# Products of the zero tile in TensorE's pauses: the first block of a two-block kernel

**Profile.** The page is one execution under the profiler, slowest core; times in us unless marked ns, Lnnn a source line. Parts: engine busy times, 40 slices in busy tenths (PEclk is TensorE's granted clock), DMA queues, the critical chain, the costliest instruction groups (busy, mean ns, idle before and its releaser), DMA issues.

```text
span 1920.4 us, 25424 instructions
## 1 busy us (share of the span) xinstructions
PE 1807.7 (94%) x10198; PEld 1389.2 (72%) x10198; DVE 946.0 (49%) x1185; ACT 727.2 (38%) x943; POOL 42.2 (2%) x55
## 2 busy tenths in 40 slices
PE   8957799999999999999968999989999999999997
PEld 8845544544544468888947888878888999888886
DVE  5474211111111167566565665766656564575665
ACT  4442111111111154345443443564435445453444
POOL 2000000000000000000000000000000000300000
PEclk9978799999999999999959999999999999999999
DMA  8523689999999965555503555535555544545561
GB/s 274 159 88 136 280 345 422 422 422 422 422 422 421 422 204 186 194 179 166 176 23 104 173 179 195 191 124 190 188 184 169 185 156 152 176 170 189 183 197 55
DMA packets 191809, 429.41 MB, mean 224 GB/s; under 512 B 7796, under 2 KB 146132, under 8 KB 167168
## 3 DMA queue, kind: packets, MB, share of 16 engines
q1 hardware_dynamic: 187952, 418.41, 59.8%
q0 software_dynamic: 3792, 10.08, 1.9%
HBM read 426.62 MB, written 1.84 MB: 223 GB/s over the span
## 4 chain that ended last, share of the span: by engine, by line
PE 80%; DMA 7%; DVE 7%; ACT 4%; issue 1%; SPq 0%; DVEq 0%; POOL 0%; ACTq 0%
PE pw L487 57%; PE acc L487 22%; DMA mring<-in_w_eu 7%; DVE wl L1555 1%; ACT arena L1295 1%; PE pw L777 1%; DVE x L1977 0%; DMA raw<-in_w_in 0%; ACT sm L1287 0%; ACT wh L1110 0%; ACT arena L1362 0%; DVE scr L1989 0%; ACT L1140 0%; DVE scr L2045 0%; ACT arena L1381 0%
## 5 line engine op out<-in xcount | busy, mean ns | idle before, releaser
L487 PE MATMUL pw<-aa,wh 128*128 128x512 f32 (+1 forms) x2512 | 701.1, 349 | 8.2 <-DVE aa L1583 7.4
L487 PE MATMUL pw<-aa,wl 128*128 128x256 f32 x1960 | 552.2, 282 | 0.0
L1555 DVE TENSOR_TENSOR wl<-raw,wh 128x2048 fp32r<-128x2048 f32 x205 | 463.5, 2298 | 169.3 <-ACT wh L1110 168.0
L487 PEld LDWEIGHTS pw<-aa,wh 128*128 128x128 f32 x2512 | 438.6, 190 | 75.2 <-DVE wl L1555 7.9
L1110 ACT ACTIVATE wh<-raw 128x2048 fp32r<-128x2048 f32 x205 | 381.1, 1905 | 35.3 <-DMA raw<-in_w_in 17.7
L487 PEld LDWEIGHTS pw<-aa,wl 128*128 128x128 f32 x1960 | 372.8, 190 | 1.5
L487 PE MATMUL acc<-wh,aa 128*128 128x512 f32 x1088 | 350.4, 396 | 12.5 <-DVE aa L1581 4.0
L487 PE MATMUL pw<-mring,arena 128*64 128x512 f32 x1536 | 338.3, 595 | 6.6 <-DMA mring<-in_w_eu 5.9
L487 PEld LDWEIGHTS pw<-mring,arena 128*64 128x64 f32 x1536 | 108.5, 137 | 209.7 <-issue 206.2
L487 PEld LDWEIGHTS acc<-wh,aa 128*128 128x128 f32 x1088 | 206.4, 190 | 60.5 <-DVE aa L1581 4.5
L487 PE MATMUL acc<-wl,aa 128*128 128x512 f32 x544 | 213.8, 393 | 0.0
(11 more groups left out here) (388 smaller groups left out, 1306.8 us busy)
## 6 DMA issues: line engine op xcount, KB each, us to landing
raw<-in_ffn_w_in SPq DMA_DIRECT2D x88, 1024.0 KB, 5.1
mring<-in_w_eg SPq DMA_DIRECT2D x64, 1024.0 KB, 16.2
mring<-in_w_eu SPq DMA_DIRECT2D x64, 1024.0 KB, 18.1
mring<-in_w_ed SPq DMA_DIRECT2D x64, 1024.0 KB, 16.9
raw<-in_ffn_w_out SPq DMA_DIRECT2D x44, 1024.0 KB, 4.9
raw<-in_odd_w_in SPq DMA_DIRECT2D x24, 1024.0 KB, 5.3
raw<-in_w_in SPq DMA_DIRECT2D x12, 1024.0 KB, 12.9
raw<-in_even_w_in SPq DMA_DIRECT2D x11, 1024.0 KB, 5.4
```

Of the source, the lines that this page charges most:

```text
L487: return pe.matmul(out, lhs, rhs, start=start, stop=stop, skip_group_check=True)
L1555: dve.tensor_tensor(wl[:, u % RING, :], raw[:, u % RING, :], wh[:, u % RING, :].bitcast(F32), ALU.subtract).then_inc(sig(f"{ep}_lo"), 1)
```

**Old kernel.**

| what | value |
|---|---|
| median of 3 runs | 1922.31 us (1920.97 to 1923.35) |
| the profiled execution, its own time | 1922.47 us |
| its span | 1920.4 us |
| TensorE busy | 1807.7 us (94%) |
| mean granted clock of TensorE over the span | 0.966 |
| chain that ended last, by engine | PE 80%, DMA 7%, DVE 7%, ACT 4% |
| TensorE's pause before the first projection | 5.32 us, to 15.35 us |
| TensorE's pause before the first head's output of the attention | 3.31 us, to 142.19 us |

**Reference program.**

```python
h = rmsnorm(x, norm1_g[l])
proj = h @ w_in[l]                                   # 1024 -> 3072
y_m = mlstm_group(c, vm, z, ...)                     # 4 heads of 128
y_d = diff_attention(qd, kd, vd, lam, rel_bias)      # 4 heads: a = p[:, 0] - lam * p[:, 1]
y_d = rmsnorm(y_d, da_norm_g[l], SUBLN_EPS) * (1.0 - lam_init)
x = x + jnp.concatenate([y_m, y_d], axis=-1) @ w_out[l]
h2 = rmsnorm(x, norm2_g[l])
x = x + hier_moe(h2, w_rg[l], b_rg[l], w_re[l], b_re[l], w_eg[l], w_eu[l], w_ed[l])
```

**Modification.**

`keep_clock(n, bank)`, n products of the zero tile, moves ahead of TensorE's first use, and is called in six more places: 20 products before the first projection, 36 before the mLSTM's heads are turned, 24 behind that, 10 behind the third head's logits, 32 before the tokens are turned for the router, and 30 behind the router's products. They write to banks of PSUM that hold nothing wanted at that time. No wait is added or taken away.

```diff
+            def keep_clock(n, bank):
+
+                for _ in range(n):
+                    zero(bank)
+
             w.more("zr")
-            for _ in range(18):
-                zero(pw[:, 3, :])
+            keep_clock(18, pw[:, 3, :])
             w.more("consts", 16)
...
+            keep_clock(20, acc[:, 3, :])
             project(0)
             project(1)
...
             diff_logits(0)
             diff_logits(1)
+            keep_clock(36, acc[:, 3, :])
             turn_heads(ob, acc[:, 0:2, :])
+            keep_clock(24, acc[:, 3, :])
             for h in range(2, NH):
                 diff_logits(h)
+                if h == 2:
+                    keep_clock(10, acc[:, 3, :])
                 diff_out(w, mm, pe, h - 2)
...
             pe.wait_ge(sig("a_used"), NA + RING)
+            keep_clock(32, pw[:, 3, :])
             turn_tokens(lambda t, c: h2[:, t, c, :], "h2_ready", 2)
...
             last.then_inc(sig("psum_for_dve"), 1)
 
+            keep_clock(30, pw[:, 3, :])
             w.more("masks")
...
-            def keep_clock(n, bank):
-
-                for _ in range(n):
-                    zero(bank)
```

**Forecast.** In the first 220 us TensorE's pauses drop the clock to 0.50, so work behind them, mostly on the chain of waits, starts at half speed. Gains of 2.4, 0.9, 2.1, 1.4, 0.4, 1.1 and 2.1 sum to 10.4 us: 1912 us, range 1907 to 1917.

**Outcome.** New time over old: 0.9964, so close to no change.

Eight runs of the changed kernel took 1915.42 to 1920.33 us, median 1917.04 us. The kernel before, with five more runs beside them, took 1920.97 to 1926.55 us over its eight, median 1925.3 us. The ratio is 0.9964, with a 95% interval of 0.9953 to 0.9975: 6.9 us faster (4.8 to 9.0) when it is applied to the 1922.31 us of before. The forecast was 10.4 us and 1912 us, in a range that ends at 1917.

What follows compares the result with a forecast made beforehand.

Steps and rivals of the forecast that it cites:

- The batches fit their pauses: All six batches: 4.2, 7.6, 5.0, 2.1, 6.7 and 6.3 us, each shorter than its pause, delaying nothing if the clock begins full.
- the 1 us allowed for: Behind the router's narrow products: the clock falls there, and the 30 zero products behind them may lose 1 us.
- The router's stretch gives 5.0 us: From token turn to gather, at full clock: turn gains 1.4 us, router's end 0.4, mask products 1.1, gather 2.1.
- The first projection gives 2.4 us: First projection, at half clock from 15.3 to about 20.6 us: full clock gains 2.4 us, limited by VectorE's feeding.
- The attention gives 3.0 us: Attention: turning the heads gains 0.9 us; the logits with the first head's output gain 2.1 us.
- The 2.1 us for the next head's output and logits: Attention: logits of 1.66 us and the like-sized work of the first head's output gain 2.1 us together.
- All behind the experts starts earlier and keeps it: Experts' stage and all behind: weights stream only as TensorE frees slots, so these start 10.4 us earlier and keep it.

**Why the prediction was wrong.**

The change made the kernel faster, by 6.9 us (4.8 to 9.0), where 10.4 us were forecast. The measured median, 1917.04 us, lies just above the forecast range of 1907 to 1917 us. The main cause of what was gained is the granted clock at the end of TensorE's two pauses around the router: with the products of the zero tile in these two alone the kernel took 1919.02 us where the kernel before, beside it, took 1923.21 us, by the ratio 4.6 us less (0.9976, 0.9965 to 0.9987), and the stretch from the end of the output projection to the first expert product fell from 34.97 to 30.05 us. With only 8 products in either pause, so that TensorE idled for another 5.92 us before the tokens' turn, the clock was at 0.50 again, the stretch took 34.93 us, and nothing was gained (ratio 1.0000).

Two terms of the forecast failed. The first projection and the attention were priced by TensorE's slow products (the projection with a small allowance for VectorE's feeding), and each gave about half of its price, 2.6 us less in all, because TensorE waited for the next unit's weights in the one and for VectorE's softmax in the other. From the 10.4 us of the forecast to the 7.39 us by which the first expert product came earlier in the pair of traces, the sum is: first projection 1.15 us short, attention 1.46 short, router 0.13 short, mLSTM 1.11 longer, output projection 0.84 shorter, the last two not in the forecast. The output projection took between 28.16 and 29.16 us over the eight traces, one each of the kernels run here, and 28.41 in one where nothing ahead of it was changed; so most of its 0.84 us can't be put down to the change.

Point by point:

- *The batches fit their pauses.* Five of six did. A zero product took 0.235 us (36 in 8.46 us), not 0.21. The 30 behind the router began at half clock, as the prediction said they might: the clock had fallen while the router's 36-column products ran. They took 8.43 us, and the products of the masks started 0.46 us behind VectorE's last step (206.70 to 207.16 us) where before it was 0.11 us. That cost 0.35 us of the 1 us allowed for.
- *The router's stretch gives 5.0 us.* It gave 4.87 us: the turn of the tokens 1.5 (forecast 1.4), the router's end 0.3 (0.4), the masks with the clearing of four banks behind them 1.7 (1.1), the gather 1.5 (2.1).
- *The first projection gives 2.4 us.* This step failed: the twelve units ended 1.25 us earlier. At full clock TensorE is through with its first unit at 21.4 us and then waits for the second, whose low part VectorE ends at 22.07 us. The forecast priced the slow products and did not look at when the next unit's weights are ready; before, the slow clock hid them. In three traces with the head's batch the units ended at the same distance from that low part, 80.6 us. In a fourth, of the change with four more zero products in the mLSTM, the weights had landed earlier, the low part was ready at 19.68 us, TensorE did not wait, and 2.38 us came off.
- *The attention gives 3.0 us.* This step failed too: 1.54 us. The turn of the heads gave the 0.9 us that were forecast. The 2.1 us for the next head's output and logits were priced as if TensorE were alone; but VectorE works at another head's softmax meanwhile, and the only wait there was to win back was VectorE's own. From VectorE's first step behind the turn of the heads to the third head's softmax it took 11.40 us before (130.84 to 142.24 us) and 11.42 us after, though the logits of that stretch fell from 1.66 to 0.93 us. The wait that was won back came later. The timeline of VectorE before shows it, 0.83 us ahead of the fourth head's softmax:

```profile
145.39 0.75 DVE L1778 SCALAR_TENSOR_TENSOR scr<-arena,sm 128x128 f32<-128x128 f32 x2
146.97 1.02 DVE L1755 SCALAR_TENSOR_TENSOR arena<-pw,gb 128x256 f32<-128x256 f32 x2 [0.83 <-PE pw L487]
```

and in the kernel after 0.15 us are left of it:

```profile
144.39 0.75 DVE L1784 SCALAR_TENSOR_TENSOR scr<-arena,sm 128x128 f32<-128x128 f32 x2
145.29 1.02 DVE L1761 SCALAR_TENSOR_TENSOR arena<-pw,gb 128x256 f32<-128x256 f32 x2 [0.15 <-DVE scr L1784]
```

So 0.68 us came off where 2.1 were forecast. The later heads fell back to half clock, as was said, and were not counted.

- *All behind the experts starts earlier and keeps it.* This held only in part. The first expert product started 7.39 us earlier, the second model 6.67 us, the end 4.4 us in this pair of traces. The experts' stage, in whose last part TensorE waits five times for the weights' transfers (5.9 us in all before, 6.6 after), took 469.75 to 471.20 us over eight traces, and the pair lies within that spread. The 0.72 us that the pair lost there stand in the first of these waits, 0.59 us before and 1.31 after; it was 0.27 to 1.31 us over the eight. In the second model, which the change doesn't touch, the pair lost 2.27 us, 1.6 of them in the last stage, from the last low part of weights (1886.17 and 1880.20 us) on, where the clock dips. Window from 1880 to 1900 us, before and then after:

```profile
1880.00:1900.00 20.00, 18.00 (x88) 14.88 (x87) 13.12 (x18) 10.59 (x19) 0.55 (x1) 1.00 0.16 59
```

```profile
1880.00:1900.00 20.00, 18.00 (x78) 14.64 (x77) 9.52 (x12) 7.35 (x13) 0.00 (x0) 0.91 0.00 0
```

Over the eight traces the second model took 1228.2 to 1229.1 us in the four without full batches at the router, and 1230.0 to 1231.0 us in the four with them, so the two groups don't overlap. But the places of the loss differ: in two traces it lies for the most part in the last stage, and these two alone have the dip there; in the two others all or most of it had come within the first 276 us of the second model (1.7 and 1.4 us). And the ratio of the runs, 6.9 us with an interval of 2.1 us to either side, allows for a loss of 2 us as well as for none. Whether a start some microseconds earlier costs there as a rule, or by chance, stays open.

- What the prediction left out: the mLSTM. It took 1.11 us longer in the profiled execution, which ate most of the head's 1.25 us. The change doesn't bring this each time: with the head's batch it took 13.56 and 13.57 us in two traces, 14.66 and 14.79 us in two others. Without that batch it took 13.55 to 13.68 us in all four, so whether the batch makes the longer form likelier stays open.

The sum by the runs agrees: without the router's batches 3.1 us came off, with them alone 4.6 us, together 7.7, against 6.9 for the whole, each with an interval of about 2 us to either side.

**What to carry to other kernels.**

When TensorE waits for several microseconds and then holds up the others, look at the clock at the end of the pause: products of a zero tile through to the end of it cut the work right behind to about half (3.61 to 1.97 us), and a pause filled only in its first part gave nothing. Price the gain as the wait that other engines lose, not as the halved time of TensorE's work: where VectorE was busy meanwhile (attention) or the next weights were not ready (head) only about half came off, and where the others waited for TensorE (router) nearly all of it did, 4.87 of 5.0 us. Size a batch from the traced time of the very product, and count what half clock costs where narrow products stand ahead of it.

**What the runs showed of the hardware.**

The granted clock's dips do not belong to places in the program. In the mLSTM, over the same instructions, three traces stayed at 1.00, three (one of them with four zero products more) had a dip of about 3.4 us that fell on the first scores (13.56 to 13.68 us), and two one of some 6.8 us that fell on the heads' products (14.66 and 14.79 us). The dips began 2.0 to 3.5 us behind the same instruction, the turn of the gates with which the mLSTM begins. The Trainium skill, page TensorE: Matmul & The Clock Gate, section What's actually happening, says that the chip's look at the activity runs freely and doesn't begin anew with a kernel. These traces agree, with the 1.1 us between the same work at 13.56 and at 14.66 us beside it. A difference of one microsecond between two traces is no evidence for a change to a stage that has such pauses.

The clock also fell while TensorE was busy. Before, it fell at about 201.5 us while the router's 36-column products ran back to back (TensorE was busy for all of 200 to 202 us, at a mean clock of 0.87):

```profile
200.00:202.00 2.00, 2.00 (x19) 2.00 (x18) 0.00 (x0) 0.19 (x1) 0.00 (x0) 0.87 1.03 371
```

In the kernel after it fell likewise, towards the end of the same products, and not in the 32 or 36 products of 512 columns. In seven of the eight traces it fell while these narrow products ran, in the eighth within half a microsecond of their end. A pause of 0.69 to 0.85 us lies right ahead of them in every trace, and no run here takes the one without the other.
